# Attention with stacked queries: the second pair of heads finished behind the second head's second block, its sine product in a buffer of its own

### What is the reference?

```python
def reference(x, ..., meta_tokens_2, ..., w_in_2, ..., attn_sinks_2, ...):
    x = first_block(x, ...)                   # not touched by the change
    return second_block(x, ...)               # two layers of _hybrid_layer

def _hybrid_layer(h, pos, w_in, ...):
    proj = h @ w_in
    (c_val, c_glu, c_gate, q, k, v, a_gate, r_x, r_gate) = jnp.split(proj, split_pts, axis=-1)
    c = c_val * jax.nn.sigmoid(c_glu)
    c = _causal_depthwise_conv_2(c, conv_dw_w, conv_dw_b)      # 31 taps
    ...
    q = _partial_rotary(q.reshape(B, L, N_HEADS, HEAD_DIM), pos)
    k = _partial_rotary(k.reshape(B, L, N_KV, HEAD_DIM), pos)
    att = _sliding_window_sink_attention(q, k, v, attn_sinks)  # softmax over 16 meta keys, 2 blocks, a sink
    y_attn = att * jax.nn.silu(a_gate)
    ...
    mixed = jnp.concatenate([y_conv, y_attn, y_lru], axis=-1) @ w_out
    return _layer_norm(DEEPNORM_ALPHA * h + mixed, ln_post_g, ln_post_b)

def _partial_rotary(x, pos):
    ...
    rot = jnp.concatenate([x1 * cos - x2 * sin, x2 * cos + x1 * sin], axis=-1).astype(x.dtype)
    return jnp.concatenate([rot, x[..., ROT_DIM:]], axis=-1)
```

### Which lines change?

The function `rope` is cut in two. `rope_sine` makes the product of the rotated queries in PSUM with the sines; `rope` does the rest. Both sine products are now made ahead of the first score block, the second pair's into `cacc`, the tile of the convolution's partial sum, which the first tap of VectorE overwrites later. The rest of the second pair's rotation stands behind the second block of head 1 instead of the second block of head 0; the third tap moves behind the fourth block. The key remainders (`key_lows`) stand between the second and third low part of unit V + 1. The semaphore `rope_done` now counts three to a group: first pair, second sine product, second pair.

```diff
--- before.py
+++ after.py
@@ -1075,7 +1075,7 @@
                         q = qst[:, i, :]
                         bank = 4 + n % 2
                         if n == 0 and i % 2 == 0:
-                            pe.wait_ge(rope_done, 2 * G + i // 2 + 1)
+                            pe.wait_ge(rope_done, 3 * G + i + 1)
                         if n == 0 and i == 0:
                             pe.wait_ge(kl_ready, G + 1)
 
@@ -1095,7 +1095,7 @@
                         if n < 2:
                             pe.wait_ge((p_first, p_ready)[n], A + i + 1)
                         if i == n == 0:
-                            pe.wait_ge(rope_done, 2 * G + 2)
+                            pe.wait_ge(rope_done, 3 * G + 2)
 
                         pe.wait_ge(pt_evac, 4 * A + 4 * i + n)
                         if n == 1 and i == 2 and not real:
@@ -2597,15 +2597,17 @@
                             ins = dve.tensor_tensor(y[:, 0:NM], mo[:], agt[:, c, 0:NM], ALU.mult)
                         ins.then_inc(o_taken, 1)
 
-                    def rope(t):
+                    def rope_sine(t, dst):
+
+                        dve.wait_ge(rot_mm, 2 * G + t + 1)
+                        return dve.tensor_tensor(cols(dst[:]), banks(4 + 2 * t), cols(sin), ALU.mult)
+
+                    def rope(t, turned):
 
                         q = qrw[:, t, :]
-                        dve.drain()
-                        dve.wait_ge(rot_mm, 2 * G + t + 1)
-                        dve.tensor_tensor(cols(t1[:]), banks(4 + 2 * t), cols(sin), ALU.mult)
                         dve.tensor_tensor(q[:, cc], q[:, cc], cos[:, cc], ALU.mult)
                         dve.drain()
-                        dve.tensor_tensor(q[:, cc], q[:, cc], t1[:, cc], ALU.add)
+                        dve.tensor_tensor(q[:, cc], q[:, cc], turned[:, cc], ALU.add)
                         dve.drain()
                         for i, (a_, b_) in enumerate(((slice(0, HD), slice(HD, P)), (slice(HD, P), slice(0, HD)))):
                             dve.tensor_copy(qst[a_, 2 * t + i, cc], q[a_, cc])
@@ -2629,12 +2631,17 @@
                                                     f(khh[own, :, 0:NM]), ALU.subtract)
                         ins.then_inc(kl_ready, 1)
 
-                    lows(V + 1)
-                    rope(0)
+                    low(V + 1, 0)
+                    low(V + 1, 1)
                     key_lows()
+                    low(V + 1, 2)
+                    low(V + 1, 3)
+                    dve.drain()
+                    rope_sine(0, t1)
+                    rope(0, t1)
+                    rope_sine(1, cacc).then_inc(rope_done, 1)
                     scored(0, 0)
                     scored(0, 1)
-                    rope(1)
                     low(V + 2, 0)
                     scored(0, 2)
                     low(V + 2, 1)
@@ -2644,11 +2651,11 @@
                     summed(0)
                     low(V + 2, 3)
                     scored(1, 1)
+                    rope(1, cacc)
+                    scored(1, 2)
                     taps(PTAPS, 11)
-                    scored(1, 2)
-                    taps(11, 12)
                     scored(1, 3)
-                    taps(12, 13)
+                    taps(11, 13)
                     scored(2, 0)
                     summed(1)
                     scored(2, 1)
```

### What does the profiler show before the change?

How to read it: one execution, slowest core, us unless ns; L and a number is a source line. 1 busy time by engine, 2 the same in 40 slices (tenths; PEclk the granted TensorE clock), 3 DMA queues, 4 the chain that set the end, 5 groups by cost and what they waited for, 6 DMA issues and landing times.

```text
span 3252.3 us, 60038 instructions
## 1 busy us (share of the span) xinstructions
PE 3143.7 (97%) x22102; PEld 2903.6 (89%) x22102; DVE 2258.2 (69%) x3137; ACT 1542.5 (47%) x2451; POOL 336.8 (10%) x341
## 2 busy tenths in 40 slices
PE   8999999999999999999979999999997999999997
PEld 7899999999999998788869999999997888887886
DVE  6677888888888887236785666666567666676657
ACT  5355555555555555232253544555226455545424
POOL 1000000000000000000000441340000224412000
PEclk9999999999999999999989999999998999999997
DMA  6344433443443435432334222223324322222432
GB/s 204 92 104 115 108 101 101 118 116 90 110 116 91 116 104 201 156 96 85 103 106 136 62 76 80 79 76 119 103 90 158 94 68 77 78 79 65 157 98 83
DMA packets 453753, 342.55 MB, mean 105 GB/s; under 512 B 20984, under 2 KB 445880, under 8 KB 450640
## 3 DMA queue, kind: packets, MB, share of 16 engines
q1 hardware_dynamic: 436032, 298.38, 31.5%
q0 software_dynamic: 8016, 24.83, 2.1%
q10 hardware_dynamic: 9552, 17.37, 1.5%
HBM read 315.04 MB, written 25.46 MB: 105 GB/s over the span
## 4 chain that ended last, share of the span: by engine, by line
PE 71%; issue 13%; DVE 7%; ACT 3%; DVEq 2%; DMA 1%; POOLq 1%; POOL 1%; ACTq 0%; SPq 0%
PE ps L685 12%; PE ps L686 12%; PE ps L687 12%; PE ps L855 9%; PE ps L858 8%; PE ps L857 8%; DVE w_low L1902 1%; PE ps L925 1%; PE ps L1128 1%; DVE w_low_blocks L1992 1%; ACT y_layer L1590 1%; DVE residual L2368 1%; ACT x_high L1592 1%; PE ps L908 1%; PE ps L1134 1%
## 5 line engine op out<-in xcount | busy, mean ns | idle before, releaser
L685 PE MATMUL ps<-x_high,w_high 128*128 128x264 f32 (+3 forms) x3584 | 1173.5, 327 | 54.4 <-DVE w_low L1902 27.2
L686 PE MATMUL ps<-x_low,w_high 128*128 128x264 f32 (+3 forms) x3584 | 1149.9, 321 | 0.0
L687 PE MATMUL ps<-x_high,w_low 128*128 128x264 f32 (+3 forms) x3584 | 1147.2, 320 | 0.0
L685 PEld LDWEIGHTS ps<-x_high,w_high 128*128 128x128 f32 x3584 | 680.1, 190 | 113.0 <-issue 53.8
L1902 DVE TENSOR_TENSOR w_low<-w_raw,w_high 128x1024 fp32r<-128x1024 f32 x340 | 416.9, 1236 | 469.6 <-ACT w_high L1255 429.0
L686 PEld LDWEIGHTS ps<-x_low,w_high 128*128 128x128 f32 x3584 | 680.4, 190 | 51.8 <-issue 3.4
L687 PEld LDWEIGHTS ps<-x_high,w_low 128*128 128x128 f32 x3584 | 678.9, 189 | 49.2
L1255 ACT ACTIVATE w_high<-w_raw 128x1024 fp32r<-128x1024 f32 x340 | 358.7, 1057 | 320.5 <-PE ps L687 292.5
L855 PE MATMUL ps<-x_high,w_high_blocks 128*128 128x256 f32 x1600 | 456.5, 285 | 0.0
L858 PE MATMUL ps<-x_high,w_low_blocks 128*128 128x256 f32 x1600 | 449.3, 281 | 0.0
L857 PE MATMUL ps<-x_low,w_high_blocks 128*128 128x256 f32 x1600 | 449.2, 281 | 0.0
(11 more groups left out here) (448 smaller groups left out, 4241.7 us busy)
## 6 DMA issues: line engine op xcount, KB each, us to landing
w_raw_blocks<-in_w_in SPq DMA_DIRECT2D x200, 512.0 KB, 5.0
w_raw<-in_w_in SPq DMA_DIRECT2D x384, 256.0 KB, 3.2
w_raw<-in_w_out SPq DMA_DIRECT2D x280, 256.0 KB, 3.0
residual<-residual_stream ACTq DMA_DIRECT2D x8, 1056.0 KB, 10.9
residual_stream<-y_layer ACTq DMA_DIRECT2D x2, 2176.0 KB, 10.1
x_natural<-in_x SPq DMA_DIRECT2D x4, 1024.0 KB, 9.1
x_feature_major<-x_stage POOLq DMA_DIRECT2D x4, 1024.0 KB, 6.9
y_sgu_feature_major<-z_silu_g POOLq DMA_DIRECT2D x8, 512.0 KB, 5.0
```

What stands on the lines that cost most here:

```text
L685: pe.matmul(dst, wh[:, j, kt, wc], xh[:, k, tok], start=first, stop=False)
L686: pe.matmul(dst, wh[:, j, kt, wc], xl[:, k, tok], start=False, stop=False)
L687: return pe.matmul(dst, wl[:, j, kt, wc], xh[:, k, tok], start=False, stop=last)
```

### How long did it take before?

| | |
|---|---|
| time, median of 3 runs | 3256.28 us (3256.25 to 3256.82) |
| profiled execution: its time, its span | 3254.12 us, 3252.3 us |
| mean granted TensorE clock | 0.986 of full speed |
| TensorE matmul busy | 3143.7 us, 97% |
| VectorE busy | 2258.2 us, 69% |
| ScalarE busy | 1542.5 us, 47% |
| GpSimd busy | 336.8 us, 10% |
| chain that ended last, by engine | TensorE 71%, issue 13%, VectorE 7%, ScalarE 3% |

### Faster or slower?

Slower: a run takes 1.2% more time than it did.

The changed kernel took 3297.0 us (median; 3294.6 to 3298.77) against 3256.27 us before (3255.39 to 3256.82): a ratio of 1.0125, 95% interval 1.0107 to 1.0142, slower by 41 us. It was forecast at 3263 us, range 3250 to 3275. The profiled execution took 3298.32 us, its span is 3296.8 us.

What follows compares the result with a forecast made beforehand. TensorE was taken to bound both layers' group loop. A new stall of 2.7 us less 0.4, against 1.4 saved, gave net 0.9 us a group, 7 us in eight groups: 3256.3 + 7 = 3263 us, range 3250 to 3275.

Steps and rivals of the forecast that it cites:

- That the second pair's rotation held up head 0's maxima, so that TensorE waited 11.0 us for GpSimd, and that this would vanish: At a group's first transposes: head 0's maxima come about 1.5 us earlier, and TensorE's wait of 1.4 us a group vanishes.
- That ScalarE takes a transposed block only behind head 1's exponentials, and TensorE would newly wait about 2.7 us a group for it: Head 0's third transposed block, evacuated 5.3 us after head 1's fourth block's copy: new stall 2.7 us, less 0.4 for doubts.
- the block was to come 2 us late and TensorE 1.4 us early: At head 0's third transposed block: these two shifts against a slack of 0.7 us before gave the new stall.
- That running beside GpSimd adds 0.5 to 1 us to the rotation: On VectorE, between head 1's second and third block: allowance on top of the rotation's about 3.95 us.
- one slow tap: VectorE's tap in the kernel before, 1.64 us while GpSimd ran: the basis for allowing 0.5 to 1 us more.
- That only the maxima of head 1 become critical: Behind the moved rotation: the only new stall forecast came through head 1's exponentials, at head 0's third transposed block.
- That a stall costs its own length: TensorE's group loop: stall of 2.7 us less 0.4 against 1.4 saved, counted as net 0.9 us a group.
- the first two terms: TensorE's group loop: 1.4 us a group saved at GpSimd's block, 2.7 less 0.4 lost at head 0's third transposed block.
- its 7: Both layers: net loss of 0.9 us a group, taken as 7 us over eight groups.

### Why was the prediction wrong?

The main cause of the 41 us is the place of the second pair's rotation on VectorE, between head 1's second and third block. With that one line moved back the kernel took 3246.85 us instead of 3297.0: the place costs 50 us, and the rest of the change gives 10 back. There are two parts to the 50. GpSimd works at that place, and the rotation stretches from 3.9 us to 8.5 us in the first layer's four groups and 9.3 us in the second's; with GpSimd's taps moved away the changed kernel took 3267.18 us, 30 us less, of which 3.2 to 4.5 us are the shift's own gain (the same shift in the kernel before: 3253.05 for 3256.27 to 3257.51 us). So 25 to 27 us of the 50 are GpSimd's taps beside the rotation. The other 23 to 25 us come with a rotation at this place that still takes 5.2 us, and delays head 1's maxima. That most of them are its own length, and not the 1.3 us by which it was still stretched, is argued from these lengths and not shown by a run.

- **That the second pair's rotation held up head 0's maxima, so that TensorE waited 11.0 us for GpSimd, and that this would vanish: right.** After the change no such wait is left, and ScalarE starts head 0's exponentials with no wait where it had stood 1.55 us.
- **That ScalarE takes a transposed block only behind head 1's exponentials, and TensorE would newly wait about 2.7 us a group for it: right in place, its size right by luck.** It waited 20.4 us in eight groups, 2.55 us each. But the block was to come 2 us late and TensorE 1.4 us early. In the second group, counted from a mark that waits for TensorE alone (1883.82 us before, 1892.68 after), the evacuation ended 4.2 us later than before (1928.02 against 1914.93), and TensorE made the score ahead of the wait 0.3 us later (1924.60 against 1915.40), because it had been held at an earlier score block first. The two misses nearly cancel in this wait. In the changed kernel with that block evacuated first, the time fell to 3284.66 us, but most of the waiting moved to later transposes.
- **That running beside GpSimd adds 0.5 to 1 us to the rotation: wrong, the first failed step.** It added 4.6 to 5.5 us. With GpSimd's taps moved away it added 1.3, and the kernel's 3267.18 us lie in the range that was forecast. I had scaled from one slow tap (1.64 us against 0.77). In the second group five of the rotation's six instructions lost time: the addition 1.89 us for 0.71, the two casts 2.44 for 0.87, the two subtractions 3.18 for 1.42, beside GpSimd, which stood at most 0.23 us between its instructions. One slowed instruction bounds nothing for a chain of six. Some 1.5 us of it came back, as the two taps behind the rotation now took 0.72 and 0.77 us for 1.64 and 1.32 before. The Trainium skill, page "SBUF — State Buffer", section "Who interferes with whom", says that a VectorE instruction with two inputs in SBUF, or a cast in a mode that uses both ports, excludes a GpSimd instruction that reads SBUF, and the later of the two waits until the other has ended. The trace agrees but for 0.16 us: the addition began at 1912.63, GpSimd's normalisation ran until 1913.97, and the addition ended at 1914.52, 0.55 us later, where it takes 0.71 us by itself.
- **That only the maxima of head 1 become critical: wrong, a step left out.** I checked the arrival of one transposed block and not that of the score blocks. In this kernel two PSUM banks take the scores in turn, so TensorE can score a block only when the block two before it has been copied out. In the second group head 1's third block was copied behind the 8.5 us rotation, 3.4 us later in the group than before (at 1920.33 and 1908.06, counted from the same mark), and TensorE waited 18.7 us for this in eight groups. With the rotation at 5.2 us this wait was gone altogether.
- **That a stall costs its own length: wrong, a term left out.** The busy time of the same 22,102 matmuls grew by 16.5 us. Some 11 us of this go by the granted clock: summed over the span, the time lost to a clock below full speed went from 47.3 to 58.6 us. In six of the eight groups the clock fell at the new waits; in the second group it was 0.90 and 0.76 of full speed over two stretches of 5 us, and 0.50 between 1929 and 1930 us. In the remaining two groups, with waits of up to 2.98 us, it did not fall. The other 5 us are not explained. The Trainium skill, page "TensorE: Matmul & The Clock Gate", Part 1, has the clock gate at one of two levels, 1.2 or 2.4 GHz. The trace of the second group agrees, with a granted clock of 1.00 and 0.50 and with starts of the matmuls 0.12 to 0.13 us apart and then 0.22 us.

The sum by measured terms: - 11.0 (GpSimd's block) + 20.4 (transposed block) + 18.7 (score block) + 16.5 (longer busy time of the matmuls) = 44.6 us, against 44.5 us between the two spans. The forecast held the first two terms; that their difference of 9.4 us is near its 7 rests on the two misses that cancel.

The rest of the change is worth something: with the rotation at its old place, but the sine product made early into its own buffer, the kernel took 3246.85 us, 0.29% less than before (interval 0.17% to 0.42%), with 4.0 us of waits for GpSimd instead of 11.0. The runs do not tell the sine product from the moved key remainders and taps here. For the sine product speaks that it took 0.71 us between head 0's scores in the kernel before, and that the wait fell by 0.88 us a group.

### What carries over to other kernels?

Before moving a chain of VectorE instructions, look at what GpSimd does in the stretch where it will stand: a chain that took 3.9 us alone took 8.5 to 9.35 us beside a nearly unbroken GpSimd stream. Check the new place against every consumer of the work behind it, the copies that free a PSUM bank as well as the result that looks critical. And price a new stall of TensorE above its length: here 28 us of added waits came with 16.5 us more of matmul time, some 11 us of it by the clock.

### What did the hardware show beside this?

The loss of clock does not follow the idle time alone. With the rotation moved back to its old place and the rest of the change kept, TensorE's time outside matmuls fell to 99.2 us (3247.0 - 3147.8), 9.4 us below the kernel before, and yet its busy time was 4.1 us higher. Of these, 2.6 us lie before 1740 us (1691.59 against 1688.96 us), in work that the change does not touch, so a few us of busy time differ between executions for no reason in the change. And the idle stretch of TensorE at the start of the second group, 1.55 us before the change and 1.86 us after, cost clock after and none before. The wait and the stretch of 5 us around it, before:

```profile
1870.10 0.36 PE L685 MATMUL ps<-x_high,w_high 128*128 128x264 f32 x1 [1.55 <-issue]
...
1868.00:1873.00 5.00, 3.45 (x29) 3.27 (x28) 3.37 (x3) 3.71 (x8) 0.00 (x0) 1.00 0.68 200
```

After:

```profile
1877.42 0.36 PE L685 MATMUL ps<-x_high,w_high 128*128 128x264 f32 x1 [1.86 <-issue]
...
1875.00:1880.00 5.00, 3.14 (x18) 2.96 (x17) 4.50 (x9) 3.72 (x8) 0.00 (x0) 0.78 0.68 206
```

What decides between the two was not tried and stays open.
